# Key sums after the projection of their slot, and half of the decay arguments one slot earlier

**Profiler page.** One profiled execution on the slowest core, in us unless ns is written; L12 is line 12 of the kernel. 1 busy time (PEld: TensorE's weight loads), 2 busy tenths in 40 slices (PEclk: granted clock), 3 DMA queues, 4 the chain that ended last, 5 costly groups with the idle time before them and its releaser, 6 DMA issues. The chain is left out here.

```text
span 2342.1 us, 24479 instructions
## 1 busy us (share of the span) xinstructions
PE 2170.9 (93%) x8320; PEld 1302.0 (56%) x8320; DVE 977.7 (42%) x2046; ACT 639.7 (27%) x1569; POOL 670.6 (29%) x961
## 2 busy tenths in 40 slices
PE   5999998788999999999987799999999889999987
PEld 4566665556676666667655544444444544444433
DVE  5443444465767667566644311102122512111116
ACT  3333342333444444444443210000000011111110
POOL 7203400044444545353544200110113112321110
PEclk9999999999999999999999799999999889999999
DMA  7302201111120202121112044310225168988835
GB/s 257 87 3 62 37 28 41 40 38 38 43 62 28 65 26 65 39 65 58 32 50 85 27 152 156 113 50 21 73 88 229 43 227 333 338 321 311 315 127 219
DMA packets 130689, 257.10 MB, mean 110 GB/s; under 512 B 70993, under 2 KB 92817, under 8 KB 116993
## 3 DMA queue, kind: packets, MB, share of 16 engines
q1 hardware_dynamic: 114032, 235.48, 29.4%
q0 software_dynamic: 16528, 20.00, 2.7%
HBM read 236.36 MB, written 37.92 MB: 117 GB/s over the span
## 5 line engine op out<-in xcount | busy, mean ns | idle before, releaser
L1058 PE MATMUL gdn_bank<-hT,w_head 128*128 128x347 f32 (+2 forms) x1408 | 482.7, 488 | 11.5 <-ACT arena L1273 5.1
L1058 PEld LDWEIGHTS gdn_bank<-hT,w_head 128*128 128x128 f32 x1408 | 258.7, 192 | 164.4 <-issue 57.6
L2461 PE MATMUL tail_bank<-arena 128*128 128x512 f32 x544 | 243.7, 601 | 2.2 <-DVE arena L2187 1.2
L2301 PE MATMUL tail_bank<-hT,arena 128*128 128x512 f32 x448 | 194.6, 592 | 0.0
L449 PE MATMUL front_bank<-hT,arena 128*128 128x347 f32 (+5 forms) x512 | 179.8, 497 | 0.0
L2461 PEld LDWEIGHTS tail_bank<-arena 128*128 128x128 f32 x544 | 102.4, 193 | 119.8 <-issue 119.8
L307 POOL DMA_DIRECT2D arena<-in_bias x192 | 101.5, 538 | 149.8 <-DVE arena L689 147.9
L2301 PEld LDWEIGHTS tail_bank<-hT,arena 128*128 128x128 f32 x448 | 84.8, 190 | 105.2 <-issue 105.0
L1473 DVE SCALAR_TENSOR_TENSOR arena<-arena,colv 128x1040 f32<-128x1040 f32 x96 | 129.4, 1348 | 2.0
L449 PEld LDWEIGHTS front_bank<-hT,arena 128*128 128x128 f32 x512 | 95.2, 194 | 57.4 <-issue 27.1
L2479 PE MATMUL tail_bank<-arena 128*128 128x512 f32 x272 | 122.5, 593 | 1.6 <-ACT arena L2581 1.6
(11 more groups left out here) (349 smaller groups left out, 3519.0 us busy)
## 6 DMA issues: line engine op xcount, KB each, us to landing
arena<-in_w_gate_up SPq DMA_DIRECT2D x34, 2048.0 KB, 8.6
arena<-in_w_down SPq DMA_DIRECT2D x34, 1024.0 KB, 11.9
w_head<-in_w_gdn SPq DMA_DIRECT2D x32, 512.0 KB, 4.2
arena<-in_w_merge SPq DMA_DIRECT2D x16, 1024.0 KB, 5.3
arena<-in_w_merge SPq DMA_DIRECT2D x16, 768.0 KB, 4.3
arena<-s_rows SPq DMA_DIRECT2D x8, 1024.0 KB, 6.9
arena<-s_rows SPq DMA_DIRECT2D x128, 64.0 KB, 3.5
arena<-s_y SPq DMA_DIRECT2D x8, 1024.0 KB, 11.8
```

Source lines behind the costliest of these rows:

```text
L1058: ins = pe.matmul(abank(n)[:, 0:hi - lo], w[:, ld % 2, c, :], hT[:, c, lo:hi], start=(c == 0), stop=(c == DC - 1))
L2301: ins = pe.matmul(bank[q][:, :], w_gate[:, DC * q + c, :], hT[:, c, META + HALF * k:META + HALF * k + HALF], start=(c == 0), stop=(c == DC ...
L2461: ins = pe.matmul(bank[2 + b % 2][:, :], xT[:, b % 2, c, :], w_up[b % RING][:, c, :], start=(c == 0), stop=(c == DC - 1))
```

**Old kernel.**

- median of the runs: 2348.95 us
- profiled execution: 2343.88 us, span 2342.1 us
- TensorE matmul busy: 2170.9 us, 93%
- VectorE busy: 977.7 us, 42%
- ScalarE busy: 639.7 us, 27%
- GpSimd busy: 670.6 us, 29%
- from 860 to 960 us: TensorE, VectorE, ScalarE, GpSimd busy: 95.89, 66.69, 47.15, 48.09 us
- granted clock in that stretch: 1.00

**Reference program.**

```python
qkv = silu(centred_conv(concat([q, k, v]), conv_w))          # five taps
k = k * rsqrt(sum(k * k, -1) + NORM_EPS)                      # and q the same way
decay = exp(where(tri, gc[:, None] - gc[None, :], -inf))      # gc: running sum of the log decay
m = where(strict, (k * beta) @ k.T * decay, 0)
u, w = triangular_solve(I + m, [v * beta, k * beta * exp(gc)])
a_qk = q @ k.T * decay
# scan over the chunks
v_new = u_c - w_c @ S
o_c = q_dec @ S + a_c @ v_new
S = S * g_last + k_dec.T @ v_new
```

**Patch.** On TensorE, the key sums of slot 10 are issued after that slot's half of a projection piece instead of before it. On VectorE, the decay arguments of the first four tiles of a head are made at the end of slot 23 of the round before, instead of in slot 0; those of the other four tiles stay in slot 0. No operation is added or removed.

```diff
@@ TensorE
-                    if a and t == 10:
-                        key_sums(i)
                     if a and t == 16:
                         query_sums(i, (0,))
                     if a and t < 18:
                         project(i, t // 6, t // 2 % 3, t % 2)
+                    if a and t == 10:
+                        key_sums(i)
                     if a and t == 17:
                         query_sums(i, (1, 2))
@@ VectorE
                     if b:
                         k, at_level = level_of(t)
                         if t == 0:
-                            args(i - 1, 0)
                             args(i - 1, 1)
                         elif t in (1, 2):
                             weighed(i - 1, t - 1)
...
                         elif k and at_level:
                             level_up(i - 1, k, at_level - 1)
+                    if a and t == TICKS - 1:
+                        args(i, 0)
```

**Outcome.** The edit hardly moved the run time (+0.21%).

The kernel after takes 2350.91 us as the median of 22 runs, the kernel before 2347.16 us in runs taken beside them; the ratio is 1.0021 with a 95% interval of 1.0013 to 1.0029, so the change costs about 4.9 us (0.0021 of 2347.16; the interval is 3.1 to 6.8 us, and the two medians lie 3.75 us apart). Its profiled execution took 2351.01 us.

The account below looks back on a forecast made before the run. The prediction took TensorE to bound the DeltaNet as long as nothing keeps it waiting. Its terms: 2348.95 less 1 (round 0) plus 3.9 (residual waits, rounds 2 to 7), about 2351.5 us, range 2343 to 2356 us.

Parts of the forecast that it names:

- Key sums behind the projection: no gain in full rounds: Slot 10 on TensorE: the 0.81 us saved come back as a wait for the spread blocks in slot 14.
- About 1 us gained in round 0: Round 0 has no chain through GpSimd to slot 14, so it alone keeps its share, about 1 us.
- A new wait for the residual in slot 1: TensorE wants the residual at 863.38, ready near 864.0: about 0.65 us of new wait, inherited by slots 6 and 14.
- the push: VectorE, slot 23: the moved half costs about 1.9 us; the residual, ready near 862.05, becomes ready near 864.0.
- Six rounds with the wait (2 to 7): The residual's wait occurs in the six rounds that both project and scan, 2 to 7: +3.9 us.
- The half of the arguments that stays ends where it did, and round 8 is harmless: VectorE's second half, its exponentials and weighing end unchanged; in round 8 TensorE waits for ScalarE soon afterwards anyway.
- The sum: Whole kernel: 2348.95 - 1 + 3.9, about 2351.5 us, +0.1%.

**Why the prediction was right, and which terms were mis-sized.**

The main cause of the outcome: the half of the decay arguments that moved to slot 23 stands on VectorE directly ahead of the residual of the next scan step, and pushes it 2.21 us later, while TensorE had only 1.19 us to spare; so in each of rounds 3 to 7 TensorE waits 0.87 us in slot 1 and starts the scan product that needs the residual (line 1177) 1.02 us later. With a slower product behind the wait that makes 1.1 us, and the rest of the round inherits it: VectorE turns the blocks in slot 10 49.55 instead of 48.42 us behind slot 0's first scan product. With the arguments moved alone the kernel took 2352.76 against 2346.32 us (1.0025), the whole loss; with the key sums moved alone 2345.47 against 2346.32 us (1.0000).

- **Key sums behind the projection: no gain in full rounds.** Right. The forecast said that the 0.81 us come back in slot 14, because the blocks that TensorE needs there come by a chain from slot 6 through GpSimd and DRAM that the key sums do not touch. With the key sums moved alone five rounds took 539.72 us against 539.71 us, with new waits of 0.29 us in slot 11 and 0.42 us ahead of slot 14. With seven of GpSimd's rows left out, so that the chain no longer binds, the same move saved 0.83 us a round (106.57 against 107.41 us). That the first wait returns already in slot 11, on GpSimd's product for the scan, was not foreseen.
- **About 1 us gained in round 0.** The waits have it, the time can neither show nor exclude it. The wait of 1.51 us for the key squares goes, and the next one, for the query squares in slot 16, grows from 1.51 to 2.13 us: 0.89 us less waiting. But the granted clock at the head of the DeltaNet differs from one execution to the next by about as much (0.7 us between two traces with seven of GpSimd's rows left out), and with the key sums moved alone the kernel took 1.0000 (0.9991 to 1.0009) of the time before, which is 2 us either way.
- **A new wait for the residual in slot 1.** Right in place and kind, mis-sized in the term: forecast 0.65 us, measured 1.02 us of delay. The forecast took 1.9 us for the push, and had TensorE start when the residual's 0.6 us were over. The trace has 2.21 us, and 0.74 us from the residual's start to TensorE's (866.82 to 867.56), which makes the slack 863.38 - (861.45 + 0.74) = 1.19 us. The three doses agree with it: with two tiles ahead the residual comes 1.16 us later (3.82 us behind line 1171) and TensorE does not wait, with four 2.21 - 1.19 = 1.02, with eight 4.16 - 1.19 = 2.97, as measured.
- **Why 2.21 and not 1.95 us.** In slot 23 the first three subtractions run beside GpSimd's products for the scan. Line 1530 in slot 23 after, with its durations min/median/max in ns, and in slot 0 before:

```profile
L1530 DVE TENSOR_SCALAR arena<-arena,tab x4: 275/486/497, 863.7 to 864.9; 128x128 f32<-128x128 f32 x4
```

```profile
L1530 DVE TENSOR_SCALAR arena<-arena,tab x8: 271/275/280, 862.0 to 864.5; 128x128 f32<-128x128 f32 x8
```

  and GpSimd after, in the same stretch:

```profile
862.23 1.85 POOL L1746 TENSOR_TENSOR arena<-arena 128x128 f32<-128x128 f32 x2 [3.98 <-PE gdn_bank L1193]
864.04 0.88 POOL L1754 TENSOR_TENSOR arena<-arena,con 128x128 f32<-128x128 f32 x2
```

  The four took 1.51 instead of 0.86 us, 0.65 more; before, it was the step at line 1611 that stood beside GpSimd, and it took 1.00 instead of 0.61 us, 0.39 more. The difference is the missing 0.26 us. The Trainium skill, "SBUF — State Buffer", section "SBUF: two separate sides", says that GpSimd and VectorE (in a two-port mode, or with two inputs in SBUF) share one pair of ports as an exclusive lock. The trace agrees in that VectorE's operations are 486 to 497 ns long beside GpSimd's and 275 ns alone; no run here separates the lock from another cause.
- **Six rounds with the wait (2 to 7).** It was five: the wait comes in rounds 3 to 7. Round 1 scans nothing and has no gate product in slot 23, so before round 2's residual the push ends early enough: the residual starts at 541.96 us and TensorE's product at 544.22 us without a wait.
- **The half of the arguments that stays ends where it did, and round 8 is harmless.** The half that stays ends 0.24 us later against slot 0's first scan product, and no wait follows from that. In round 8 the forecast had TensorE's later wait for ScalarE take up the delay. That wait (2.95 us) does go, but only 1.75 of the 2.20 us are taken up: the round took 96.16 us, and 96.10 us with the arguments moved alone, against 95.66 and, with the key sums moved alone, 95.50 us. With two tiles ahead it took 94.76 us, so half a microsecond is within what this round varies by; what is shown is that no time came back.
- **The sum.** The forecast was +2.5 us net, where its own terms, 3.9 less 1, add up to +2.9. Measured are +4.9 us (1.0021, 1.0013 to 1.0029). The pair of traces has 5 rounds at 1.15 us and 0.5 us in round 8, 6.2 us in all, which lies inside the interval of 3.1 to 6.8 us. The direction and the range held, and part of that is luck: one round fewer than forecast worked against a loss a round that is three quarters larger. Of the 1.15 us a round 1.02 are the later start of line 1177 and 0.08 its slower product behind the wait.

**What to carry to other kernels.**

Work that is moved into "the end of the round before" on an in-order engine is only free if the engine is idle there; otherwise it delays whatever stands next, and what counts is how much time the consumer of that next item has to spare. Read that slack from the trace (consumer's start, less producer's start and the lag between them) before moving anything: here 1.19 us, which two tiles fit and four did not. A wait that is removed upstream of a rendezvous with a longer chain is only moved; to get its worth the chain must be shortened first, and only then does the other gain appear (5.5 us for the shorter chain and 6.3 us more for the key sums, of which 4.2 us are shown in rounds 3 to 7; part of the rest is a difference in clock at the head).

**What the runs showed of the hardware.**

In some rounds a wait of 2.8 us on TensorE cost more than itself. With all eight tiles' arguments ahead, the mean granted clock in the stretch behind the wait was 0.64, 0.66 and 0.68 in three rounds, part of it at 1.2 and part at 2.4 GHz, and 1.00 in the two others, with the same wait of 2.81 or 2.82 us ahead of it; eight products of 347 columns took 3.94 or 4.19 us there against 2.50 us. Each such round lost 1.77 us on top of the wait. Behind the 0.87 us wait of the changed kernel the clock stayed at 1.00 (861.00 to 872.00 us).

Shorter waits close together can do it too. In slot 14 of round 6 the changed kernel waits 1.73 and then 0.55 us. Stretches behind the first of these waits, after and before (length, busy time of the engines, then the granted clock, DMA share and GB/s):

```profile
1033.00:1040.00 7.00, 5.57 (x25) 4.74 (x26) 6.44 (x13) 1.84 (x5) 6.39 (x5) 0.76 0.00 0
```

```profile
1028.00:1035.00 7.00, 5.20 (x29) 3.89 (x30) 6.35 (x12) 2.31 (x7) 6.21 (x5) 1.00 0.00 0
```

The kernel before waits 1.34 and 0.55 us there. The length of the waits does not decide it: with the key sums moved alone they were 1.73 and 0.55 us as in the changed kernel and the clock stayed at 1.00, with the arguments moved alone they were 1.22 and 0.55 us and it was 0.76. The fall in round 6 did not lengthen the round, as TensorE's next two waits for ScalarE (0.83 and 0.68 us before) took it up. The Trainium skill, "TensorE: Matmul & The Clock Gate", section "What's actually happening", has it that "the default state is throttled, and activity releases the throttle"; the trace agrees, in that each fall named here came behind waits and the clock was back at 1.00 a few microseconds later.

A subtraction of 128x128 on VectorE took 486 to 497 ns beside GpSimd's products and 275 ns alone.
